# Second layer's attention: scaling the softmax weights inside the turn, by diagonals that GpSimd makes

**Profile.** The page is one execution under the profiler, slowest core; times in us unless marked ns, Lnnn a source line. Parts: engine busy times, 40 slices in busy tenths (PEclk is TensorE's granted clock), DMA queues, the critical chain, the costliest instruction groups (busy, mean ns, idle before and its releaser), DMA issues.

```text
span 2308.1 us, 29724 instructions
## 1 busy us (share of the span) xinstructions
PE 2234.1 (97%) x11070; PEld 1625.1 (70%) x11070; DVE 1384.6 (60%) x3555; ACT 554.4 (24%) x1405; POOL 64.3 (3%) x79
## 2 busy tenths in 40 slices
PE   7999999999999999999999999999999999999987
PEld 6785678888888886557888888888767633333333
DVE  6696667666565648997765656767776422222224
ACT  2202342100010114774210100233563111111110
POOL 0000000000000000000000000000010011111000
PEclk9998999999999999999999999999999999999999
DMA  5221112222222321001222222222104899999997
GB/s 208 73 75 33 36 56 87 80 89 92 91 83 83 131 73 37 1 1 39 90 92 88 80 89 92 92 92 74 55 19 188 318 419 422 425 423 423 424 425 309
DMA packets 60208, 346.56 MB, mean 150 GB/s; under 512 B 9248, under 2 KB 10144, under 8 KB 42208
## 3 DMA queue, kind: packets, MB, share of 16 engines
q1 hardware_dynamic: 55360, 335.03, 38.1%
q0 software_dynamic: 3840, 6.46, 0.7%
q10 hardware_dynamic: 864, 3.15, 0.3%
HBM read 337.59 MB, written 17.30 MB: 154 GB/s over the span
## 4 chain that ended last, share of the span: by engine, by line
PE 73%; DMA 7%; DVE 5%; issue 1%; ACT 1%; SPq 0%; DVEq 0%; POOLq 0%
PE bank L613 26%; PE bank L619 7%; PE bank L626 7%; PE bank L634 7%; DMA places<-in_experts 7%; PE bank L2846 6%; PE bank L2854 3%; PE bank L602 2%; PE bank L2806 1%; PE bank L1007 1%; PE bank L992 1%; DVE exps L2077 1%; PE bank L1019 1%; PE bank L2819 1%; PE bank L1214 1%
## 5 line engine op out<-in xcount | busy, mean ns | idle before, releaser
L2846 PE MATMUL bank<-places,xT 128*64 128x512 f32 x824 | 183.9, 594 | 14.0 <-DMA places<-in_experts 13.9
L3053 DVE TENSOR_SCALAR square<-bank,mt 128x256 f32<-128x256 f32 x32 | 15.5, 484 | 287.0 <-ACT rope L2958 287.0
L2846 PEld LDWEIGHTS bank<-places,xT 128*64 128x64 f32 x824 | 59.4, 137 | 132.8 <-issue 118.1
L613 PE MATMUL bank<-u,ring 128*128 128x256 f32 x552 | 131.5, 381 | 1.1 <-DVE y_ab L1831 1.1
L1797 DVE TENSOR_TENSOR third<-first,bank 128x256 f32<-128x256 f32 x106 | 44.5, 420 | 146.7 <-PE bank L613 146.0
L1463 ACT ACTIVATE exps<-exps,small 128x128 f32<-128x128 f32 (+1 forms) x192 | 106.6, 560 | 79.0 <-DVE small L2077 78.4
L613 PE MATMUL bank<-h_sums,w_sum 128*128 128x256 f32 x512 | 121.0, 380 | 0.0
L613 PE MATMUL bank<-h,ring 128*128 128x256 f32 x512 | 121.0, 380 | 0.0
L613 PEld LDWEIGHTS bank<-u,ring 128*128 128x128 f32 x552 | 104.1, 191 | 17.4 <-issue 2.8
L613 PE MATMUL bank<-u_mlp_sums,w_sum 128*128 128x256 f32 x480 | 113.4, 380 | 0.0
L613 PE MATMUL bank<-u_mlp,ring 128*128 128x256 f32 x480 | 113.4, 380 | 0.0
(11 more groups left out here) (519 smaller groups left out, 4329.2 us busy)
## 6 DMA issues: line engine op xcount, KB each, us to landing
places<-in_experts SPq DMA_DIRECT2D x56, 2048.0 KB, 35.5
ring<-in_dense SPq DMA_DIRECT2D x216, 512.0 KB, 4.2
places<-in_experts SPq DMA_DIRECT2D x40, 1024.0 KB, 23.8
x<-in_experts SPq DMA_DIRECT2D x12, 1024.0 KB, 37.3
w<-in_experts SPq DMA_DIRECT2D x10, 1024.0 KB, 31.4
consts<-in_experts SPq DMA_DIRECT2D x10, 1024.0 KB, 32.2
x<-in_experts SPq DMA_DIRECT2D x4, 2048.0 KB, 32.3
consts<-in_consts SPq DMA_DIRECT2D x1, 2310.5 KB, 16.9
```

What stands on the lines that cost most here:

```text
L613: ins = pe.matmul(bank, w[:, j, :], x(j), start=j == 0, stop=j == 3)
L2846: ins = k.pe.matmul(bank[a * CAP:(a + 1) * CAP, :], xT[:, kk % 4, kk // 4, :], w[:, (2 * (kk % 2) + a) * EH:(2 * (kk % 2) + a + 1) * EH], ...
```

**Timings so far.**

| | before |
|---|---|
| time, median of 3 | 2304.69 us (2303.46 to 2310.64) |
| profiled execution | 2309.42 us, its span 2308.1 us |
| PE busy | 2234.1 us (97%) |
| DVE busy | 1384.6 us (60%) |
| ACT busy | 554.4 us (24%) |
| POOL busy | 64.3 us (3%) |

**Task.**

```
    p_s = masked_softmax(s_s, valid_s[:, :, None])
    o_s = jnp.einsum('bghqk,bgqkd->bqghd', p_s, v_g)
    ...
    p_w = masked_softmax(s_w, valid_w)
    o_w = jnp.einsum('bghqk,bkgd->bqghd', p_w, vw)
    out = gb[..., 0:1] * o_c + gb[..., 1:2] * o_s + gb[..., 2:3] * o_w
```

**Patch.** VectorE no longer scales the exponentials; it only makes the reciprocals. GpSimd, idle here before, multiplies the identity by the reciprocal of the sum and by the gate, which gives a 128x128 diagonal for each head of each item (eight buffers). TensorE no longer transposes against the identity: it multiplies the unscaled exponentials, as the stationary operand, with the diagonal, so that turn and scaling are one matmul. The copy of bank 5 (second head) goes from ScalarE to VectorE for the items with b >= 2; the others stay on ScalarE.

```diff
@@ buffers
+        k.diag = sb("gate_diag", [P, 8, P], stack=st)
@@ program
         vector_program(k)
+        pool_nsa(k)
         pool_sb(k)
@@ pe_nsa_turn
         pe.wait_ge(s["c_scaled"], 2 * n + a + 1)
-        e = sized_tile(k, n, b, a)
+        e, d = sized_tile(k, n, b, a), k.diag[:, (2 * n + a) % 8, :]
         for j in range(b + 1):
-            ins = pe.transpose(k.bank[4 + a][:, j * P:(j + 1) * P], e[:, j * P:(j + 1) * P], k.const("ident"))
+            ins = pe.matmul(k.bank[4 + a][:, j * P:(j + 1) * P], e[:, j * P:(j + 1) * P], d, start=True, stop=True)
         ins.then_inc(s["c_t_done"], 1)
@@ act_nsa_turned
-    for a in range(2):
+    for a in range(1 if b >= 2 else 2):
@@ dve_nsa
-            dve_nsa_scale(k, step - 2)
+            dve_nsa_totals(k, step - 2)
+        if 0 <= step - 3 < len(NSA) and NSA[step - 3][2] >= 2:
+            dve_nsa_turned(k, step - 3)
@@
-def dve_nsa_scale(k, n):
-    dve, s, own = k.dve, k.s, k.dve_own
-    m, x, b = NSA[n]
+def dve_nsa_totals(k, n):
+    dve, s = k.dve, k.s
     neg, total, inv = soft_columns(k, n)
     dve.wait_ge(s["c_exp_done"], 2 * n + 2)
-    dve.wait_ge(own.sem, own.link(dve.reciprocal(inv, total)))
-    for a in range(2):
-        e, q = sized_tile(k, n, b, a), 6 * m + 3 * a + 1 + x
-        dve.tensor_scalar(e, e, inv[:, a:a + 1], k.gt[:, b, q:q + 1], ALU.mult, ALU.mult).then_inc(s["c_scaled"], 1)
+    dve.reciprocal(inv, total).then_inc(s["c_inverse"], 1)
+
+def dve_nsa_turned(k, n):
+    dve, s = k.dve, k.s
+    m, x, b = NSA[n]
+    nsa_weights_free(k, dve, n)
+    dve.wait_ge(s["c_t_done"], 2 * n + 2)
+    dve.tensor_copy(k.ceT[x][1][:, 0:b + 1, b * P:(b + 1) * P],
+                    k.bank[5][:, 0:P * (b + 1)].rearrange("p (j t) -> p j t", t=P)).then_inc(s["c_turned1"], 1)
@@
+def pool_nsa(k):
+    pool, s = k.pool, k.s
+    for n, (m, x, b) in enumerate(NSA):
+        neg, total, inv = soft_columns(k, n)
+        pool.wait_ge(s["c_inverse"], n + 1)
+        for a in range(2):
+            q = 6 * m + 3 * a + 1 + x
+            if n >= 4:
+                pool.wait_ge(s["c_t_done"], 2 * (n - 4) + a + 1)
+            pool.tensor_scalar(k.diag[:, (2 * n + a) % 8, :], k.const("ident"), inv[:, a:a + 1], k.gt[:, b, q:q + 1],
+                               ALU.mult, ALU.mult).then_inc(s["c_scaled"], 1)
```

More of the change, by code:

```diff
@@ L300, in signals @@
     s.new("lg_done", "masked", "exp_done", "t_done", "turned0", "turned1")
-    s.new("c_lg_done", "c_masked", "c_exp_done", "c_scaled", "c_t_done", "c_turned0", "c_turned1", "c_weighed")
+    s.new("c_lg_done", "c_masked", "c_exp_done", "c_inverse", "c_scaled", "c_t_done", "c_turned0", "c_turned1", "c_weighed")
     s.new("gates_exp", "cmp_k_in", "cmp_v_in", "cmp_2_in")
```

**Estimate beforehand.** TensorE was to become the limit, needing 23.8 to 24.8 us in a 21.1 us group; with some 0.5 us idle staying, net +3.2 us for each of eight pairs, +26 us, gave 2331 us (2318 to 2344).

**Outcome.** The kernel now needs 1.2% more time.

| | before | after |
|---|---|---|
| time, median | 2305.38 us (2303.46 to 2310.64) | 2333.36 us (2330.60 to 2334.41) |
| span of the profiled execution | 2308.1 us | 2333.0 us |
| PE busy | 2234.1 us | 2267.2 us |
| DVE busy | 1384.6 us | 1356.6 us |
| ACT busy | 554.4 us | 543.6 us |

The ratio after to before is 1.0116, with a 95% interval of 1.0096 to 1.0135: slower, by 28 us or 1.2%. VectorE and ScalarE were relieved by 28.0 and 10.8 us; TensorE got 33.1 us more and GpSimd 55.9 us more.

A forecast was written before the change was run, and what follows sets the result against it.

The forecast's parts named there:

- The price of the pass: TensorE's turn: each of 40 diagonal matmuls per pair of heads costs one more pass, 0.11 to 0.13 us, 4.3 to 5.3 us.
- Who is the limit: Attention, per pair of heads: TensorE, busy 19.47 of 21.10 us, needs 23.8 to 24.8 us and becomes the limit.
- The relief itself: Per pair, VectorE loses 7.1 us of scalings, gains 2.2 us of ScalarE's copies; about 13.8 us VectorE, 13.6 ScalarE left.
- The idle time left: TensorE, per pair: most of 1.6 us idle absorbed by earlier weights and side-by-side copies; some 0.5 us stays.
- GpSimd keeps up: GpSimd makes sixteen 128x128 diagonals in eight steps, at up to 0.84 us for a two-tensor operation of that shape.
- The two copies side by side: Turned heads' copies, on ScalarE and VectorE together, help absorb TensorE's 1.6 us idle; no size of their own.
- The rival that was named: TensorE's turn: diagonal matmul costs no more than transpose, TensorE stays 19.5 us, kernel about 2297 us; chance of faster 0.05.
- The sum: Whole kernel: net +3.2 us for each of eight pairs of heads, +26 us, giving 2331 us.

**Why the forecast of a slower kernel was right, and where its steps were off.**

The forecast was 2331 us (2318 to 2344), slower. A pair of heads below is eight steps of the attention with 40 blocks to turn; there are eight pairs, and their times are read in the traces from one multiplication of the values to the next but one.

**The main cause.** The kernel became 28 us slower (ratio 1.0116, 1.0096 to 1.0135) because a transpose on TensorE was turned into a real f32 matmul, which leaves two records of work in the trace where the transpose leaves one (640 for 320). The kernel before with this one edit, its transposes written as matmuls against the identity and all scaling and copying left where it was, took 2332.92 us against 2306.66: ratio 1.0115 (1.0082 to 1.0149). In its trace a pair of heads took 24.46 us, against 21.13 before and 24.72 in the changed kernel, so this edit is 3.33 of the 3.59 us. Of the rest, doing the scaling with GpSimd's diagonals added 0.03 us and giving VectorE a share of the copies 0.23. With the transposes put back into the changed kernel (scaling left out, diagonals still waited for) one pair of heads fell from 24.72 to 21.2 or 21.3 us.

**The price of the pass.** It was put at 0.11 to 0.13 us for each of 40 blocks, 4.3 to 5.3 us for a pair of heads, from how the time of a group of transposes grows with its blocks and from the records of a matmul of the same shape elsewhere in the trace. TensorE's busy time rose from 19.49 to 23.97 us, by 4.48 us, 0.112 us for each block. The trace after shows what was expected from the records: eight transposes were 8 records and 1.09 us, eight matmuls are 16 records and 2.05 us. The Trainium skill, "Perfetto Trace Analysis", section "Transposes", advises to use transpose for a logical transpose rather than a standard matmul; this trace agrees, with 1.09 us against 2.05. The Trainium skill, "TensorE: Matmul & The Clock Gate", section "Terms", calls the transpose mode 4x faster for FP32; between these two forms the trace shows 2.05 / 1.09 = 1.9x, and for this kernel that decides.

**Who is the limit.** The forecast said that TensorE, at 19.5 of 21.1 us already the fullest engine, would become the limit and that the slack of VectorE and ScalarE would be worth nothing. It was so: TensorE is busy 23.97 of 24.72 us. Between 912 and 1060 us VectorE's wait for the logits rose from 4.7 to 32.9 us. The relief itself was put too high: VectorE was to fall from 18.7 to about 13.8 us for a pair of heads and ScalarE from 15.8 to 13.6; such a pair shows 15.1 us for VectorE (a pair with more of its other work fell from 20.10 to 16.66) and 14.4 to 14.5 for ScalarE. The sixteen scalings were counted at 7.1 us by the mean of each, but two kernels that differ only in where the scaling is done show 20.46 and 14.49 us of VectorE, 6.0 us: in the traces the records of scalings that follow one another overlap. Nothing hung on it, as neither engine was the limit.

**The idle time left.** The forecast took 0.5 us of TensorE's 1.6 us of idle time to stay, and gave two reasons for the shrinking: the weights would be ready earlier, and the copies of the two turned heads to SBUF would run side by side, one on ScalarE and one on VectorE. The size was near (0.75 us stayed), but both reasons missed, so the near hit on this term is luck. With the transposes written as matmuls and nothing else changed, so with the old weights and copies, the idle time was 0.53 us already: beside the longer turns TensorE's wait for the scaled weights fell from 10.9 to 3.2 us, between 912 and 1060 us. The new way of scaling brought TensorE nothing further: the scaling on the path to the turn was replaced by a chain of reciprocal, hand-over to GpSimd and diagonal behind the same operations in VectorE's program, and with all copies on ScalarE this left 0.56 us idle (23.93 us busy of 24.49). With no diagonals to wait for TensorE had no idle time at all (23.89 us), so what waiting for them costs in the changed kernel is 0.83 us for each pair of heads, 5.8 us over the seven and a half pairs between the first and the last multiplication of the values. That GpSimd keeps up was right for its load: sixteen diagonals at 0.448 us are 7 us of 24.7.

**The two copies side by side.** The forecast counted them as a help. With all copies back on ScalarE the kernel took 2332.04 us, against 2333.36 with VectorE's share: no difference that the times can show. In the traces a pair of heads is 0.23 us shorter with ScalarE alone (24.49 against 24.72), so VectorE's copies are a small loss. Why they cost this is not shown; TensorE's wait for the diagonals was 4.5 us with them and 3.4 without, between 912 and 1060 us.

**The rival that was named.** It said that if the diagonal cost TensorE no more than a transpose, most of TensorE's waits would go and the kernel would take about 2297 us. That was too good: in the changed kernel with the transposes put back, which still waits for the diagonals, a pair of heads took 21.2 to 21.3 us, against 21.13 before, so no gain was there to be had. Only with the wait for GpSimd gone as well did it take 19.88 us, 1.25 us less than before; from the first to the last multiplication of the values that kernel took 144.19 us, 8.9 us less than before.

**The sum.** 8 x 3.2 = 26 us was forecast, 2331 us. The 3.2 came from the low end of the range for the second pass (TensorE at 23.8 us) and 0.5 us idle; with the high end it would have been 4.2 us, or 34 us for eight pairs. Measured are 23.97 and 0.75 us, so a pair grew by 3.59 us and eight pairs would grow by 28.7. The whole kernel's medians differ by 28.0 us. In the profiled executions the growth from the first logits of this attention to its last multiplication of the values was 30.0 us, and 5.1 us of it were taken back by parts ahead and behind that the change does not touch (24.9 us between the spans). That the time came out 2.4 us from the forecast is thus partly luck.

**What to carry to other kernels.**

Before work is folded into a transpose on TensorE, count records: here a transpose of a 128x128 f32 block left one and a matmul of the same shape two, so the fold nearly doubled the cost of the turn (1.09 to 2.05 us for eight blocks), and with TensorE the fullest engine most of this came out of the time (3.6 of 4.5 us for a pair of heads). Relief of an engine that is not the limit is worth only the waits that it ends; here the scaling sat behind other work in VectorE's program, and a chain over a third engine from the same place gave back the same wait (24.49 us for a pair of heads against 24.46, with the copies alike). To price such a wait, take away what is waited for as well as the operation: a transpose or a matmul, with the wait for the diagonals or without, showed that the wait costs 1.3 to 1.4 us for each pair of heads with a cheap turn, and 0.8 us with a dear one.

**What the runs showed of the hardware beyond what was expected.**

A diagonal (one multiplication of the 128x128 identity by two per-row scalars on GpSimd) took 0.44 to 0.45 us in most places, but up to 0.88 us in the kernel that transposes but still waits for the diagonals (the row gives the least, median and longest in ns):

```profile
L2479 POOL TENSOR_SCALAR gate_diag<-consts,small,gates x128: 440/452/882, 889.6 to 1052.8; 128x128 f32<-128x128 f32 x128
```

The timeline of that kernel shows a pair of diagonals at the usual pace and a slow pair beside VectorE's rotation, which reads two tiles from SBUF:

```profile
936.97 0.88 POOL L2479 TENSOR_SCALAR gate_diag<-consts,small,gates 128x128 f32<-128x128 f32 x2 [0.48 <-DVE small L2275]
...
938.99 1.31 POOL L2479 TENSOR_SCALAR gate_diag<-consts,small,gates 128x128 f32<-128x128 f32 x2 [1.14 <-DVE small L2275]
...
939.26 0.72 DVE L1995 TENSOR_TENSOR rope<-y_c,consts 128x512 f32<-128x512 f32 x1
```

Two diagonals took 1.31 us there and 0.88 us elsewhere. The Trainium skill, "GPSIMD Engine Reference", section "Specifications", says that GpSimd's way to SBUF is shared with VectorE and contended by VectorE's instructions with two SBUF inputs. The traces agree: from 912 to 1050 us, in this kernel and in the changed one with its copies back on ScalarE (longest diagonal 0.860 us), every pair of diagonals that took 0.97 us or more overlapped such a TENSOR_TENSOR of VectorE, for 0.2 us or longer. In the kernel after, three pairs overlapped one, for 0.27 us at most, and took the usual 0.88 us; its longest diagonal was 0.535 us. So the two stand side by side in the traces; no run was made to test that one causes the other.
